# Weights in one circular buffer by their own width, their loads behind the first x tile, modulation weights in other down tiles, and the last norm but one inside the closing up-projection

### What is the reference?

```python
def layer_forward(x, c, ...):
    mod = silu(c) @ w_ada + b_ada                       # 1024 -> 6*1024
    sh1, sc1, g1, sh2, sc2, g2 = split(mod, 6)
    h = rmsnorm(x, norm1_g) * (1 + sc1) + sh1
    q, k, v, pu, su, sv, gates = split(h @ w_in)
    ya = windowed_attention(q, k, v, sink)              # chunks of 64, window 128
    yb = pool_mixer(pu); yc = spatial_gate(gelu(su), rmsnorm(gelu(sv)))
    merged = sig(ga)*(ya @ w_o_attn) + sig(gb)*(yb @ w_o_pool) + sig(gc)*(yc @ w_o_sgu)
    x = x + g1 * (merged @ w_out)
    h2 = rmsnorm(x, norm2_g) * (1 + sc2) + sh2
    a, b = split(h2 @ ffn_w_up)                         # 1024 -> 2*2816
    f = (gelu(causal_conv3(a)) * b) @ ffn_w_down        # 2816 -> 1024
    return x + g2 * f
# twice; then y = rmsnorm(x, final_norm_g)
```

### Which lines change?

It does four things. The four buffers become one of the same size (16384 columns) in which groups lie one behind another at their own width, and a load waits for the groups whose columns it takes. GpSimd's first weight load waits until the first x tile has landed. The twelve modulation groups of layer 1 leave the down-projection of item 0 and stand in tiles 1 to 6 of those of items 1 and 2. The final norm of item 16 (the last but one) moves from the last `project` into the `up` of item 17: a square behind each of steps 4 to 11, the partial sums behind steps 12 and 13, TensorE's sum after its eighth up group, the reciprocal root ahead of ScalarE's step 17, and two scalings behind each of steps 18 to 21.

```diff
-NBUF = 4
+WRING, NW = 16384, 12
@@ def ada_after(i, kind, g):
-    if i < 3 and kind == "down" and g % 2:
-        return 1, 4 * i + g // 2
+    if i in (1, 2) and kind == "down" and 1 <= g <= 6:
+        return 1, 6 * i - 7 + g
@@ build_program
-    wbuf = [sb("wbuf%d" % i, [128, 4096], BF16) for i in range(NBUF)]
+    wring = sb("wring", [128, WRING], BF16)
...
+    def squared_f(i):
+        return G if i < NI - 2 else HT[0]
...
+    wide = [4096 if key[0] == "ada" else WIDTH[key[1:]] for key in groups]
+    lies, takes, living, at = [], [], [], 0
+    for n, w in enumerate(wide):
+        at = 0 if at + w > WRING else at
+        takes.append([m for m in living if lies[m] < at + w and at < lies[m] + wide[m]])
+        living = [m for m in living if m not in takes[n]] + [n]
+        lies.append(at)
+        at += w
@@ pe_program
         def group(key, k):
             n = place[key]
-            e.wait_ge(W[n % NBUF], n)
-            return wbuf[n % NBUF][:, 0:WIDTH[key[1:]]].rearrange("p (k c) -> p k c", k=k)
+            e.wait_ge(W[n % NW], n)
+            return wring[:, lies[n]:lies[n] + wide[n]].rearrange("p (k c) -> p k c", k=k)
@@ project
-            if j >= NI and ITEMS[j - 2][1] == 1:
-                norm(j - 2, "f")
@@ up
+                if (i, j) == (NI - 1, 7):
+                    norm(i - 1, "f")
@@ act_program, project
-            if j >= 2 and ITEMS[j - 2][1] == 1:
+            if 2 <= j < NI and ITEMS[j - 2][1] == 1:
                 root(j - 2, "f")
@@ act_program, up
             for f in range(FT):
+                if (i, f) == (NI - 1, 17):
+                    root(i - 1, "f")
@@ dve_program, up
                 if f >= 1:
                     times_b(f - 1)
+                if i == NI - 1 and 4 <= f < 12:
+                    square_f(i - 1, f - 4)
+                elif i == NI - 1 and 12 <= f < 14:
+                    presum(i - 1, "f", f - 12)
+                elif i == NI - 1 and f >= 18:
+                    for k in range(2 * f - 36, 2 * f - 34):
+                        final(i - 1, k)
@@ pool_program
-            key, o = groups[n], W[n % NBUF]
-            slot = wbuf[n % NBUF]
-            if n >= NBUF:
-                e.wait_ge(*used[n - NBUF])
-                if kept_here(n - NBUF):
-                    e.wait_ge(KEPT[n % NBUF], n - NBUF)
+            key, o, slot = groups[n], W[n % NW], wring[:, lies[n]:lies[n] + wide[n]]
+            for m in takes[n]:
+                e.wait_ge(*used[m])
+                if kept_here(m):
+                    e.wait_ge(KEPT[m % NW], m)
...
+        e.wait_ge(XIN[0], 0)
         for n in range(len(groups)):
             load(n)
```

More of the change, by code:

```diff
@@ L361, in build_program @@
     lets = {}
-    W = [Sig("w%d" % i) for i in range(NBUF)]
+    W = [Sig("w%d" % i) for i in range(NW)]
     XIN = [Sig("x_in%d" % i) for i in range(4)]
-    KEPT = [Sig("kept%d" % i) for i in range(NBUF)]
+    KEPT = [Sig("kept%d" % i) for i in range(NW)]
     OUT, LD, LDS, LDG, LDC, SGW, SNGR, YOUT, STOUT = [Sig(n) for n in (
@@ L434, in mod_group @@
             n = place[key]
-            e.wait_ge(W[n % NBUF], n)
-            wv = wbuf[n % NBUF][:].rearrange("p (k c) -> p k c", k=8)
+            e.wait_ge(W[n % NW], n)
+            wv = wring[:, lies[n]:lies[n] + 4096].rearrange("p (k c) -> p k c", k=8)
             pb, full = bank(key, b)
@@ L456, in norm @@
                 e.wait_ge(PRE, key)
-                src = G if w == "f" else HT[i % 2]
+                src = squared_f(i) if w == "f" else HT[i % 2]
                 for k in range(2):
@@ L965, in presum, with square_f, final @@
                 e.tensor_tensor(out=src[:, 0:2, cs], in0=src[:, 0:2, cs], in1=src[:, 2:4, cs], op=ALU.add).then_inc(PRE, (i, "n", w))
-        def squares_f(i):
-            out = G if i < NI - 1 else HT[0]
-            if i + 1 < NI:
+        def square_f(i, k):
+            out = squared_f(i)
+            if k == 0 and i < NI - 2:
                 e.wait_ge(M, (i + 1, 7))
[L972 to L978, removed]
-            e.wait_ge(RSTD, (i, "f"))
[L980 to L984, removed]
+            e.wait_ge(*evicted((i, "down", k)))
+            for sg in xspans(i, "y"):
+                ins = e.tensor_tensor(out=out[:, k, sg.cs], in0=X[:, k, sg.xs], in1=X[:, k, sg.xs], op=ALU.mult)
+            ins.then_inc(SQF, (i, k))
+        def final(i, k):
+            e.wait_ge(RSTD, (i, "f"))
+            for sg in xspans(i, "y"):
+                ins = e.scalar_tensor_tensor(out=X[:, k, sg.xs], in0=X[:, k, sg.xs], scalar=fng[:, k:k + 1], in1=rstd[0][:, sg.cs],
+                                             op0=ALU.mult, op1=ALU.mult)
+            ins.then_inc(FIN, (i, k))
         def mod(l, g):
@@ L1040, in project @@
                 presum(j - 1, 2, 1)
-            if j >= 2 and ITEMS[j - 2][1] == 1:
-                squares_f(j - 2)
+            if 2 <= j < NI and ITEMS[j - 2][1] == 1:
+                for k in range(KT):
+                    square_f(j - 2, k)
                 presum(j - 2, "f", 0)
@@ L1103, in project @@
                     windows((j, "s"), puTb[:, :, 16 + nP:64 + nP], 32, nP, 0, None)
-            if j >= 2 and ITEMS[j - 2][1] == 1:
-                final(j - 2)
+            if 2 <= j < NI and ITEMS[j - 2][1] == 1:
+                for k in range(KT):
+                    final(j - 2, k)
         def gate_sum(j, g4):
@@ L1281, in dve_program @@
             both(i)
-        squares_f(NI - 1)
-        final(NI - 1)
+        for k in range(KT):
+            square_f(NI - 1, k)
+        for k in range(KT):
+            final(NI - 1, k)
     def pool_program(e):
@@ L1295, in load @@
         def load(n):
-            key, o = groups[n], W[n % NBUF]
-            slot = wbuf[n % NBUF]
-            if n >= NBUF:
-                e.wait_ge(*used[n - NBUF])
-                if kept_here(n - NBUF):
-                    e.wait_ge(KEPT[n % NBUF], n - NBUF)
+            key, o, slot = groups[n], W[n % NW], wring[:, lies[n]:lies[n] + wide[n]]
[3 more added lines that the diff above has]
+                    e.wait_ge(KEPT[m % NW], m)
             if key[0] == "ada":
-                e.dma_start(out=slot[:, :], in_=wada_d[key[1], key[2]]).then_inc(o, n, 16)
+                e.dma_start(out=slot, in_=wada_d[key[1], key[2]]).then_inc(o, n, 16)
                 return
@@ L1307, in load @@
             if l == 0 or key[0] <= keeper(row):
-                e.dma_start(out=slot[:, 0:width], in_=wl_d[l, row][:, 0:width]).then_inc(o, n, 16)
+                e.dma_start(out=slot, in_=wl_d[l, row][:, 0:width]).then_inc(o, n, 16)
             else:
                 m = place[(keeper(row),) + key[1:]]
-                e.wait_ge(KEPT[m % NBUF], m)
-                e.dma_start(out=slot[:, 0:width], in_=wb_d[row][:, 0:width]).then_inc(o, n, 16)
+                e.wait_ge(KEPT[m % NW], m)
+                e.dma_start(out=slot, in_=wb_d[row][:, 0:width]).then_inc(o, n, 16)
         def keep(n):
             row, width = ROW[groups[n][1:]], WIDTH[groups[n][1:]]
-            e.wait_ge(W[n % NBUF], n)
-            e.dma_start(out=wb_d[row][:, 0:width], in_=wbuf[n % NBUF][:, 0:width]).then_inc(KEPT[n % NBUF], n, 16)
+            e.wait_ge(W[n % NW], n)
+            e.dma_start(out=wb_d[row][:, 0:width], in_=wring[:, lies[n]:lies[n] + width]).then_inc(KEPT[n % NW], n, 16)
+        e.wait_ge(XIN[0], 0)
         for n in range(len(groups)):
```

### What did one profiled run look like?

How to read it: one execution, slowest core, us unless ns; L and a number is a source line. 1 busy time by engine, 2 the same in 40 slices (tenths; PEclk the granted TensorE clock), 3 DMA queues, 4 the chain that set the end, 5 groups by cost and what they waited for, 6 DMA issues and landing times.

```text
span 4548.8 us, 72888 instructions; the slowest of 8 cores (4525.8 to 4548.8 us)
## 1 busy us (share of the span) xinstructions
PE 4270.4 (94%) x24118; PEld 2111.8 (46%) x24508; DVE 2529.0 (56%) x4860; ACT 2161.4 (48%) x4139; POOL 409.3 (9%) x777
## 2 busy tenths in 40 slices
PE   3689999988999999999999999999999999999996
PEld 2444444445444444444444444444444454444454
DVE  2454554635565556556564656555664647565746
ACT  2354444526363545545453635445453537354535
POOL 1000000000000000000000000000001010000010
PEclk9799999999999999999999999999999999999998
DMA  9999989999898879899899889787888689554555
GB/s 192 159 178 157 159 147 155 155 164 169 147 176 140 154 132 175 163 176 163 162 174 165 178 147 169 159 182 154 159 166 179 167 166 174 171 163 150 181 175 164
DMA packets 140139, 746.62 MB, mean 164 GB/s; under 512 B 17728, under 2 KB 30016, under 8 KB 83072
## 3 DMA queue, kind: packets, MB, share of 16 engines
q0 software_dynamic: 111568, 704.07, 80.9%
q1 hardware_dynamic: 28208, 37.85, 2.9%
HBM read 1211.77 MB, written 53.44 MB: 278 GB/s over the span
## 4 chain that ended last, share of the span: by engine, by line
PE 76%; DMA 11%; another core or an unknown queue 4%; DVE 3%; issue 3%; ACT 3%; DVEq 0%; ACTq 0%; SPq 0%; POOL 0%; POOLq 0%
PE ps L115 76%; DMA sb_wbuf<-wl 7%; DMA sb_wbuf<-wada 2%; DMA sb_x<-xT 1%; DVE sb_G L121 1%; ACT sb_ab L118 1%; ACT sb_hT L118 1%; DVE sb_acc L124 1%; DVE sb_x L124 1%; DMA wb<-sb_wbuf 1%; ACT sb_acc L118 0%; DVE sb_dT L124 0%; DVE sb_hT L121 0%; ACT L118 0%
## 5 line engine op out<-in xcount | busy, mean ns | idle before, releaser
L115 PE MATMUL ps<-sb_hT,sb_wbuf 128*128 128x512 bf16 (+3 forms) x12040 | 2502.9, 366 | 61.3 <-DMA sb_wbuf<-wl 34.3
L115 PEld LDWEIGHTS ps<-sb_hT,sb_wbuf 128*128 128x128 bf16 x12240 | 1198.8, 98 | 1341.2 <-issue 81.3
L115 PE MATMUL ps<-sb_G,sb_wbuf 128*128 128x512 bf16 (+3 forms) x3069 | 689.6, 370 | 17.6 <-DVE sb_G L121 6.1
L124 DVE SCALAR_TENSOR_TENSOR sb_ab<-sb_G,ps 128x512 f32<-128x512 bf16 (+3 forms) x432 | 276.2, 653 | 659.6 <-PE ps L115 604.1
L124 DVE SCALAR_TENSOR_TENSOR sb_acc<-sb_ab,sb_consts,sb_acc 128x512 f32<-128x512 f32 (+4 forms) x880 | 579.9, 660 | 48.7 <-DVE sb_acc L124 2.8
L139 POOL DMA_DIRECT2D sb_wbuf<-wl x544 | 287.6, 529 | 3089.9 <-PE ps L115 2890.9
L118 ACT ACTIVATE sb_ab<-ps 128x512 f32<-128x512 f32 (+5 forms) x724 | 480.3, 685 | 34.7 <-PE ps L115 34.1
L115 PEld LDWEIGHTS ps<-sb_G,sb_wbuf 128*128 128x128 bf16 x3168 | 299.9, 99 | 356.8 <-issue 82.3
L118 ACT ACTIVATE sb_hT<-sb_acc,sb_modT 128x512 bf16<-128x512 f32 (+3 forms) x320 | 194.4, 653 | 541.7 <-DVE sb_acc L124 539.8
L118 ACT ACTIVATE sb_G<-ps 128x512 bf16<-128x512 f32 (+7 forms) x512 | 266.4, 557 | 197.4 <-PE ps L115 185.5
L118 ACT ACTIVATE sb_acc<-sb_acc,sb_consts 128x512 f32<-128x512 f32 (+4 forms) x440 | 276.4, 637 | 91.3 <-DVE sb_acc L124 90.3
(11 more groups left out here) (106 smaller groups left out, 2971.2 us busy)
## 6 DMA issues: line engine op xcount, KB each, us to landing
sb_wbuf<-wl POOLq DMA_DIRECT2D x305, 1024.0 KB, 12.8
sb_wbuf<-wb POOLq DMA_DIRECT2D x91, 1024.0 KB, 6.7
sb_wbuf<-wl POOLq DMA_DIRECT2D x112, 768.0 KB, 8.6
sb_wbuf<-wl POOLq DMA_DIRECT2D x112, 704.0 KB, 9.0
sb_wbuf<-wada POOLq DMA_DIRECT2D x24, 1024.0 KB, 10.2
sb_wbuf<-wb POOLq DMA_DIRECT2D x32, 768.0 KB, 4.7
wb<-sb_wbuf POOLq DMA_DIRECT2D x22, 1024.0 KB, 12.6
sb_wbuf<-wb POOLq DMA_DIRECT2D x32, 704.0 KB, 4.8
```

The lines of the kernel that those rows point to most:

```text
L115: return Ins(self.raw and self.raw.matmul(out, lhsT=l, rhs=r, start=start, stop=stop), self.lets)
L124: return Ins(self.raw and self.raw.scalar_tensor_tensor(**kw), self.lets)
```

### How fast was the old version?

| what | value |
|---|---|
| median of the timed runs | 4541.37 us |
| profiled execution, its own time | 4550.34 us |
| its span on the slowest core (core 4) | 4548.8 us |
| TensorE matmuls busy | 4270.4 us (94%) |
| VectorE busy | 2529.0 us (56%) |
| ScalarE busy | 2161.4 us (48%) |
| GpSimd's queue (weights), share of 16 DMA engines | 80.9%, 704.07 MB |
| mean granted TensorE clock, slowest core | 0.981 |

### What was expected?

TensorE was taken as busy 94% of the span, so the change could only touch waits at its edges. Start +3, modulation -6, ring -8 and closing +4 summed to -7 us, giving 4534 us, range 4512 to 4552 us.

### What happened to the run time?

New time over old: 1.0165, so slower.

| what | before | after |
|---|---|---|
| median of the timed runs | 4548.39 us | 4619.92 us |
| ratio of the times | | 1.0165, 95% interval 1.0135 to 1.0194 |
| profiled span | 4548.8 us | 4620.3 us |
| TensorE busy | 4270.4 us | 4301.2 us |
| VectorE, ScalarE busy | 2529.0, 2161.4 us | 2528.4, 2168.2 us |

The change made the kernel 1.65% slower, some 71 us by the two traces. The work and the bytes are the same, and the DMA engines are idle more. Chips differ by some 20 us in the time of the kernel before, so ratios are taken within one job only, that is, from runs on one chip.

A forecast was written before the change was run, and what follows sets the result against it.

The forecast's parts named there:

- The ring: Layer-weight waits: denser gates and down groups put between four and five groups ahead instead of four; 8 us gained.
- The modulation groups: Four groups in item 0 cost TensorE 8.5 us of waits, moved into wider items perhaps 2.5 us; 6 us gained.
- The start: Loading x first brings the first norm sooner, but later x tiles compete with the weights; 3 us lost.
- The closing: About 9.5 us gained ahead of the last up-projection; in it VectorE adds some 10 us, ScalarE 3.5 us; 4 us lost.
- The rival: Start loses 8 us, closing 10 us, modulation and ring give 8 us together: 4551 us; no chance of its own given.

### Why was the prediction wrong?

**The main cause.** The forecast was 4534 us, in a range of 4512 to 4552 us; the runs behind the ratio took 4615 to 4622 us. The one circular buffer (the ring) was taken to let more weight groups be ahead; it also let fewer be ahead, at the wrong places. A group that is wider than what lies where it goes covers two older groups, and then its load waits for the one three places back instead of four. By the kernel's own rule of placing groups 27 of its 726 loads do. That idles the DMA engines, in five items just ahead of the stretch in which the next x tile has to be loaded and they are full. Giving the k/v group and the down groups of items 1 and 2 the full 4096 columns, with nothing else changed, after which no load waits for the group three places back, took the changed kernel from a ratio of 1.0165 to 1.0069: more than half of the loss.

**The ring.** The step that took 8 us off the waits for layer weights, because between four and five groups are ahead instead of four, was wrong in its sign. With the four buffers replaced by the ring and nothing else changed, the kernel had a ratio of 1.010, by two runs, some 45 us slower. Its reason was wrong too: of 57 us of waits for layer weights none came back (68.7 us in the changed kernel), and the cost came where the prediction did not look, at the x tiles. In the changed kernel the second up-projection group of each item went out 8.1 us behind a norm matmul (a small matmul that sums a norm's columns) instead of 0.5 us, and the DMA engines were 0.47 busy in those 10 us instead of 1.01. Behind it they were full until the next x tile was in, so x landed late, ScalarE waited for it up to 6.7 us and TensorE behind ScalarE and VectorE 7.0 us: in the five stretches in which an x tile is loaded, 34.1 us of the 71 us were lost. With full room for the k/v group the kernel with the ring alone lost 8.6 us in these stretches instead of 50.5 us, at a ratio of 1.0038 (1.0020 to 1.0056) instead of 1.010. In the changed kernel the same room brought them to 8.0 us by the trace, but the ratio only from 1.0165 to 1.0149 (1.0102 to 1.0196), or 1.0125 without its longest run.

The load that comes late is not the whole of it. The ring alone, held to never more than four groups ahead but with the late load left in, had a ratio of 1.0043 (1.0021 to 1.0065). So the late load and the loads that go out earlier than before each cost much less without the other, as far as the two runs of the ring alone tell; how they act together is not shown.

**The modulation groups.** The step was that the four groups taken out of item 0 gain 8.5 us and cost 2.5 us in the wider items. The first half was too small: item 0's stretch got 21.2 us shorter. The second was too small by far: items 1 and 2 got 30.0 and 23.9 us longer. Even the same move in four equal buffers made them 13.4 and 16.8 us longer, and item 0 16.5 us shorter, by its trace; its ratio of 1.0006 (0.9975 to 1.0037) shows neither the 6 us forecast as gain nor a loss. In the ring, down groups of 2816 columns between modulation groups of 4096 made five loads around each of the two projections wait for the third group back. This is GpSimd's timeline of the changed kernel and then TensorE's, in item 1:

```profile
607.69 0.53 POOL L140 DMA_DIRECT2D sb_wring<-wada  x1 [12.01 <-PE ps L116]
608.21 0.54 POOL L140 DMA_DIRECT2D sb_wring<-wl  x1
625.69 0.53 POOL L140 DMA_DIRECT2D sb_wring<-wada  x1 [16.94 <-PE ps L116]
626.21 0.54 POOL L140 DMA_DIRECT2D sb_wring<-wl  x1
626.73 0.55 POOL L140 DMA_DIRECT2D sb_wring<-wada  x1
643.41 0.53 POOL L140 DMA_DIRECT2D sb_wring<-wl  x1 [16.13 <-PE ps L116]
```

```profile
618.27 0.99 PE L116 MATMUL ps<-sb_scT,sb_wring 128*128 128x2 bf16 x32 [8.69 <-DMA sb_wring<-wada]
636.63 0.99 PE L116 MATMUL ps<-sb_scT,sb_wring 128*128 128x2 bf16 x32 [9.05 <-DMA sb_wring<-wada]
```

GpSimd waits 16.9 us for TensorE, issues two or three loads at once, and TensorE waits 9 us for them: each stands still while the other works. In the changed kernel with full room for the k/v group alone the stretch from the end of the first attention to item 4 lost 25.2 us; with full room for the down groups of items 1 and 2 as well it lost 3.7 us, and the ratio fell from 1.0149 (1.0102 to 1.0196) to 1.0069. So it was the move and the dense layout together that cost, which a sum of parts taken one by one could not have.

**The start** was about right in size: 3 us lost were forecast for loading x first, and 3.1 us were lost by the end of the first attention. The first norm came 6.3 us sooner, and then TensorE waited 11.9 us for a weight group. No run had this part alone; on their slowest cores the four traced kernels with it lost 2.2 to 3.4 us there, and the four others without it gained 1.0 to 2.7 us.

**The closing** was right in sign, and its two terms were both nearly sized: the last norm but one inside the last up-projection was to cost 4 us in all, and cost 7.2 us. (Four kernels with the closing of before had the gap between the same two norm matmuls within 0.7 us of before, so it is this part that costs.) The up-projection starts 4.8 us behind its norm instead of 10.8 us, and VectorE's first step in it comes 6.0 us behind that start instead of 8.7 us: 8.7 us gained where 9.5 us were forecast. The up-projection still takes 70.6 us to the first matmul of the down-projection behind it instead of 57.6 us, so the rest of it grew by 15.6 us, where 13.5 us were forecast. VectorE, ScalarE and TensorE in it, after:

```profile
4529.06 0.76 DVE L122 TENSOR_TENSOR sb_hT<-sb_x 128x128 bf16<-128x128 f32 x2
4531.76 0.75 DVE L122 TENSOR_TENSOR sb_hT<-sb_x 128x128 bf16<-128x128 f32 x2
...
4568.67 1.67 DVE L125 SCALAR_TENSOR_TENSOR sb_x<-sb_x,sb_consts,sb_rstd 128x128 f32<-128x128 f32 x4
```

```profile
4559.29 1.28 ACT L119 ACT_TABLE_LOAD   x1
...
4563.56 1.28 ACT L119 ACT_TABLE_LOAD   x1
```

```profile
4534.67 2.12 PE L116 MATMUL ps<-sb_hT,sb_wring 128*128 128x288 bf16 x16 [0.56 <-DVE sb_G L122]
...
4579.71 12.35 PE L116 MATMUL ps<-sb_G,sb_wring 128*128 128x288 bf16 x88 [9.67 <-DVE sb_G L122]
```

With a square in each step the steps are 2.7 us apart, where ScalarE had paced them at 2.16 us before; two table loads come on top, and TensorE's wait for the last product, with the scalings ahead of it, went from 6.1 to 9.7 us.

**The rival** named in the prediction, slower by the start and the closing, gave 4551 us and had neither the x tiles nor the move and the ring together in it. The x tiles lay outside the waits that were counted.

**What stays open.** The ring with room for k/v but nothing else of the change still had a ratio of 1.0038 (1.0020 to 1.0056), some 17 us, of which the trace shows 8.6 us at x tiles. The ring held to four groups ahead had 1.0043 with the late load in it; the two remedies were not put together. The changed kernel with full room for the k/v group and for the down groups of items 1 and 2 still had 1.0069, some 31 us. Its cores 0 to 3 ended 28 to 32 us behind those of before: 5 to 7 us of it are at the start, -3 to 11 us at the modulation groups, 5 to 14 us at the x tiles and 10 to 13 us in the closing. The closing cost more there than the 7 to 9 us that it cost in the changed kernel: in the first 24 us of the last down-projection TensorE's granted clock was 0.74 to 0.89 on these cores, where the changed kernel had 0.88 (core 1) and 0.94 (cores 0 and 4). Why it was lower is not shown.

### What carries over to other kernels?

A ring of unequal pieces is only as deep as its worst overlap: write down for every load which older group it waits for, and compare it with the buffers it replaces. Where the DMA engines are full, look at what arrives last in the full stretch, here an x tile in another queue, which paid for the hole ahead of it. Parts of a change that use the same queue are to be priced together, since one may be harmless in the old layout and dear in the new one.

### What did the runs show of the hardware?

A 2 MB store in the sync engine's queue took 58.4 us to land beside a full weight queue in the kernel before, where the two queues had 1207 and 1039 packets and 91.3% and 10.2% of the engines' time, and 8.2 us late in the same kernel, with 28% of the engines' time for the weights. A 2 MB load of x took 41.7 us in the changed kernel.

The same kernel before took a median of 4564.8 us on one chip and 4541.2 us on another, a difference as large as several of the effects sought here. Traces of different jobs differ likewise: the one of the move in four buffers ended 14 us behind that of before, at a ratio of 1.0006.

TensorE's granted clock was 0.83 on the mean of the 110 us in which it waited for modulation weights, against 0.89 with the same groups in four buffers. TensorE had stood still for up to 9.1 us at a time there, where the other had 5.2 us. From 630 to 635 us, inside the wait of 9.1 us, the clock was 0.50, the lower level of 1.2 GHz; from 655 to 665 us, with no wait of a microsecond, it was 1.00, the upper level of 2.4 GHz.
